# Two fetches per token, early row tables, a mean taken by linearity, an early third unit, and expert weights handed over in half units

**Profile.** One profiled execution on the slowest core, in us unless ns is written; L12 is line 12 of the kernel. 1 busy time (PEld: TensorE's weight loads), 2 busy tenths in 40 slices (PEclk: granted clock), 3 DMA queues, 4 the chain that ended last, 5 costly groups with the idle time before them and its releaser, 6 DMA issues.

```text
span 1642.0 us, 22903 instructions
## 1 busy us (share of the span) xinstructions
PE 1606.4 (98%) x8756; PEld 1414.5 (86%) x8756; DVE 1226.8 (75%) x1052; ACT 983.0 (60%) x821; POOL 82.6 (5%) x91
## 2 busy tenths in 40 slices
PE   8999999999999999999999999999999999999996
PEld 8999999999989998887888888888888888777775
DVE  4467554444454676998987888987888888989987
ACT  4453433333344536777776777776777776776763
POOL 1001111000020000000000000000000000110200
PEclk8999999999999998999999999999999999999999
DMA  9423444444444233999998999998999999999992
GB/s 300 145 88 135 154 147 143 145 153 153 146 161 142 90 135 108 357 373 363 382 380 320 382 368 375 391 368 326 371 378 381 380 364 362 359 377 373 369 363 73
DMA packets 226548, 446.62 MB, mean 272 GB/s; under 512 B 10530, under 2 KB 72688, under 8 KB 226416
## 3 DMA queue, kind: packets, MB, share of 16 engines
q1 hardware_dynamic: 223904, 434.16, 73.8%
q0 software_dynamic: 2560, 11.29, 1.8%
HBM read 439.90 MB, written 8.67 MB: 273 GB/s over the span
## 4 chain that ended last, share of the span: by engine, by line
PE 85%; DVE 7%; issue 3%; ACT 3%; DMA 2%; SPq 1%; DVEq 0%; ACTq 0%
PE ps L929 14%; PE ps L912 11%; PE ps L914 11%; PE ps L913 11%; PE ps L597 11%; PE ps L598 10%; PE ps L599 10%; DVE wlo L1263 3%; ACT whi L1004 2%; PE ps L888 1%; PE ps L942 1%; DMA raw<-in_moe_w_gate 1%; PE ps L629 1%; PE ps L670 1%; DMA raw<-in_moe_w_down 1%
## 5 line engine op out<-in xcount | busy, mean ns | idle before, releaser
L1263 DVE TENSOR_TENSOR wlo<-raw,whi 128x2048 fp32r<-128x2048 f32 x410 | 933.0, 2291 | 236.9 <-ACT whi L1004 235.1
L1004 ACT ACTIVATE whi<-raw 128x2048 fp32r<-128x2048 f32 x410 | 784.4, 1915 | 229.0 <-PE ps L599 85.1
L912 PE MATMUL ps<-whi,xg 128*128 128x512 f32 x896 | 357.3, 399 | 15.0 <-DVE wlo L1263 14.9
L914 PE MATMUL ps<-whi,xg 128*128 128x512 f32 x896 | 350.3, 391 | 0.0
L913 PE MATMUL ps<-wlo,xg 128*128 128x512 f32 x896 | 349.9, 391 | 0.0
L597 PE MATMUL ps<-xh,whi 128*128 128x320 f32 x832 | 260.2, 313 | 0.3
L598 PE MATMUL ps<-xl,whi 128*128 128x320 f32 x832 | 257.5, 310 | 0.0
L599 PE MATMUL ps<-xh,wlo 128*128 128x320 f32 x832 | 257.5, 309 | 0.0
L912 PEld LDWEIGHTS ps<-whi,xg 128*128 128x128 f32 x896 | 168.5, 188 | 57.6 <-DVE wlo L1263 19.7
L914 PEld LDWEIGHTS ps<-whi,xg 128*128 128x128 f32 x896 | 168.6, 188 | 36.5
L913 PEld LDWEIGHTS ps<-wlo,xg 128*128 128x128 f32 x896 | 168.9, 188 | 32.9
(11 more groups left out here) (292 smaller groups left out, 1385.9 us busy)
## 6 DMA issues: line engine op xcount, KB each, us to landing
raw<-in_moe_w_gate SPq DMA_DIRECT2D x112, 1024.0 KB, 7.6
raw<-in_moe_w_up SPq DMA_DIRECT2D x112, 1024.0 KB, 7.7
raw<-in_moe_w_down SPq DMA_DIRECT2D x112, 1024.0 KB, 7.2
raw<-in_w_in SPq DMA_DIRECT2D x24, 1024.0 KB, 5.5
raw<-in_ffn_w_gate SPq DMA_DIRECT2D x14, 1024.0 KB, 4.9
raw<-in_ffn_w_up SPq DMA_DIRECT2D x14, 1024.0 KB, 4.9
raw<-in_ffn_w_down SPq DMA_DIRECT2D x14, 1024.0 KB, 5.0
raw<-in_w_out SPq DMA_DIRECT2D x8, 1024.0 KB, 4.9
```

Of the source, the lines that this page charges most:

```text
L912: pe.matmul(bank[:], xh_k, wh, start=k == 0, stop=False)
L914: mm = pe.matmul(bank[:], xl_k, wh, start=False, stop=k == KT - 1)
L1004: act.activation(flat(whi, n, SPLIT), flat(raw, n, RAW), ACT.Copy).then_inc(hi_ready, 1)
L1263: dve.tensor_tensor(flat(wlo, n, SPLIT), flat(raw, n, RAW), flat(whi, n, SPLIT).bitcast(F32), ALU.subtract).then_inc(lo_ready, 1)
```

**Timings so far.**

- median of 3 runs: 1643.92 us (1641.44 to 1646.51)
- profiled execution: 1643.64 us, span 1642.0 us
- TensorE matmul busy: 1606.4 us, 98%
- TensorE weight load busy: 1414.5 us, 86%
- VectorE busy: 1226.8 us, 75%
- ScalarE busy: 983.0 us, 60%
- moved by DMA: 446.62 MB, mean 272 GB/s

**Task.**

```python
def _trunk(x, ...):
    for l in range(DEPTH):                       # DEPTH = 2, ALPHA = 4 ** 0.25
        m, nb, ns = _mixer(x, ...)
        x = _layer_norm(ALPHA * x + m, ln_mix_g[l], ln_mix_b[l])
        f = _swiglu(x, ...) if l % 2 == 0 else _moe(x, ...)
        x = _layer_norm(ALPHA * x + f, ln_ffn_g[l], ln_ffn_b[l])

def _layer_norm(x, g, b):
    mu = mean(x); var = mean((x - mu) ** 2)
    return (x - mu) * rsqrt(var + 1e-5) * g + b

def _moe(x, router, w_gate, w_up, w_down):       # D_FF = 3584, 8 experts
    top_v, top_i = top_k(x @ router, 2)
    combine = sum(one_hot(top_i, 8) * softmax(top_v)[..., None], axis=1)
    return sum(combine[:, e:e+1] * (silu(x @ w_gate[e]) * (x @ w_up[e])) @ w_down[e]
               for e in range(8))
```

**Modification.** Five parts:

- Experts' units are split and handed over in halves of 1024 columns. `hi_ready`, `lo_ready` and `unit_used` count in halves everywhere (the mixers and the dense part step by two and stay in whole units); loads still wait for a whole unit.
- Each token tile is fetched twice, not three times: the row and the gate of the last but one expert are put in place of the row that is missing. The second fetch follows the last parking directly, and each fetch of a tile has a semaphore of its own. The rows' tables are computed in the first pair (chunks 8 to 12), not in the last.
- The split of the third experts' unit goes ahead of the router's other work.
- The last two down units run column half by column half, after both are split, with the kept parts of `acc` put ahead of and between them.
- The last norm's mean comes from the sums of the addends: sums of `acc` and of the last expert's rows by accumulating outputs, then small matmuls with the gates. ScalarE sums the squares (`Square` with a bias of minus the mean); VectorE's `bn_stats` and `bn_aggr` go.

```diff
@@ gpsimd
             pool.wait_ge(rows_known, 1)
             fetch(0, y_1)
-            fetch(1, y_2)
             park(pairs, 0, last_parked)
             pool.wait_ge(last_parked, 16)
-            pool.wait_ge(combined, 2 * TT)
-            fetch(2, y_2)
-            pool.wait_ge(y_fetched[2], 16 * TT)
+            fetch(1, y_2)
+            for t in range(TT):
+                pool.wait_ge(y_fetched[1][t], 16)
@@ tensor, pair()
-                        pe.wait_ge(lo_ready, upto(n + 1, i, PER_PAIR))
                         for j in range(4):
                             k = 4 * half + j
+                            if j % 2 == 0:
+                                pe.wait_ge(lo_ready, upto(2 * n + j // 2 + 1, i, 2 * PER_PAIR))
...
-                        mm.then_inc(unit_used, 1)
+                            if j % 2:
+                                mm.then_inc(unit_used, 1)
+                    elif part == "down" and steps is FINAL and c == PC - 1:
+                        if half == 0:
+                            pe.wait_ge(m_hid, upto(PC + 1, i, PC))
+                            kept(0)
+                            kept(1)
+                            pe.wait_ge(job_read, upto(turned[c], i, PER_JOBS))
+                            last_down(i, U_MOE + unit)
@@ tensor
+            def last_down(i, n):
+                pe.wait_ge(lo_ready, upto(2 * (n + 2), i, 2 * PER_PAIR))
+                for d, cols in enumerate(HALVES):
+                    if d:
+                        kept(2)
+                    for k in range(4):
+                        for hT, ws in ((hT_hi, (whi, wlo)), (hT_lo, (whi,))):
+                            for w in ws:
+                                mm = pe.matmul(ps[4 + d][:], hT[:, (PC - 1) % 2, k, :],
+                                               slot(w, n + k // 2, SPLIT, 2)[:, k % 2, cols],
+                                               start=False, stop=k == 3 and hT is hT_lo)
+                    mm.then_inc(ys_done, 1)
+
+            def combine():
+                pe.wait_ge(ys_lo_ready, 1)
+                for t in range(TT):
+                    newest(0, t)
+                pe.wait_ge(sum_ready, 1)
+                for t in range(TT):
+                    tokens = slice(P * t, P * t + P)
+                    pe.matmul(ps[4][:, t:t + 1], gT_hi[:, tokens].bitcast(F32), ys_sum[:], start=True, stop=False)
+                    mm = pe.matmul(ps[4][:, t:t + 1], gT_lo[:, tokens].bitcast(F32), ys_sum[:], start=False, stop=True)
+                mm.then_inc(mean_tok, 1)
+                pe.wait_ge(ys_lo_ready, 2)
+                for t in range(TT):
+                    newest(1, t)
@@ scalar, round_unit (vector's rest_unit likewise, by hi_ready and lo_ready)
-                act.activation(flat(whi, n, SPLIT), flat(raw, n, RAW), ACT.Copy).then_inc(hi_ready, 1)
+                for h in range(2):
+                    act.wait_ge(unit_used, upto(2 * (n - SPLIT) + h + 1, i, 2 * per))
+                    act.activation(part(whi, n, SPLIT, h), part(raw, n, RAW, h), ACT.Copy).then_inc(hi_ready, 1)
@@ scalar, router (vector likewise: rest_unit ahead of the wait for lg_done)
+                round_unit(U_MOE + AHEAD)
                 for n, j in enumerate(XT_ORDER):
@@ scalar, final_norm
+                act.wait_ge(mean_ready, 1)
                 for t in range(TT):
-                    act.wait_ge(mv_ready, t + 1)
-                    act.activation(rs_tok[0:n, t:t + 1], mv[0:n, t, 1:2], ACT.Ln, bias=cst[0:n, 0:1]
+                    for d in range(2):
+                        act.wait_ge(r_tok, TT * d + t + 1)
+                        act.activation(hm[0:n, d, :], ps[OUT_BANKS[t][d]][0:n, :], ACT.Square,
+                                       bias=neg_mean[0:n, t:t + 1], accum_out=sq_sums[0:n, t, d:d + 1]).then_inc(sq_tok, 1)
...
@@ vector, rows_of_tokens
+                    step(dve.tensor_tensor(gate_1, gate_1, gate_6, ALU.add))
+                    step(dve.tensor_tensor(row_1, row_1, row_6, ALU.add))
@@ vector, pair()
                             if first:
                                 tables(c, step)
+                                rows_of_tokens(c - 8, step)
                             if last:
-                                rows_of_tokens(c, step)
-                                if 6 <= c < 6 + TT:
-                                    combine(0, y_1, c - 6)
-                                    combine(1, y_2, c - 6)
-                                elif 10 <= c < 12:
-                                    combine(2, y_2, c - 10)
-                                    if c == 11:
-                                        combine(2, y_2, 2)
+                                if 3 <= c < 3 + TT:
+                                    combine(0, y_1, c - 3)
+                                elif 9 <= c < 9 + TT:
+                                    combine(1, y_2, c - 9)
@@ vector, final_norm
-                        dve.bn_stats(stats[0:n, t, d, :], ps[OUT_BANKS[t][d]][0:n, :]).then_inc(z_ready, 1)
-                    dve.bn_aggr(mv[0:n, t, :], stats[0:n, t, :, :].rearrange("p a b -> p (a b)")).then_inc(mv_ready, 1)
+                dve.scalar_tensor_tensor(out=neg_mean[:], in0=ps[4][:, 0:TT], scalar=-1.0 / D, in1=acc_sum[:],
+                                         op0=ALU.mult, op1=ALU.add).then_inc(mean_ready, 1)
+                centered_rows(0)
                 for t in range(TT):
-                    spread_of(t)
-                    finished(t, spread)
+                    if t + 1 < TT:
+                        centered_rows(t + 1)
+                    finished(t)
```

More of the change, by code:

```diff
@@ L285, in hybrid_stream_step @@
         ctl = sbl("ctl", [1, 16], I32)
-        stats = sbl("stats", [P, TT, 2, 6])
-        mv = sbl("mv", [P, TT, 2])
         rs_tok = sbl("rs_tok", [P, TT])
+        acc_sum = sbl("acc_sum", [P, TT])
+        ys_sums = sbl("ys_sums", [P, 4])
+        ys_sum = sbl("ys_sum", [P, 1])
+        sq_sums = sbl("sq_sums", [P, TT, 2])
+        neg_mean = sbl("neg_mean", [P, TT])
+        eps_1 = sbl("eps_1", [P, TT])
         pick_g = x[:, :, :].rearrange("p k t -> p (k t)")[:, 2 * D:2 * D + TT * P].rearrange("p (t s) -> p t s", t=TT)
@@ L332, in hybrid_stream_step @@
             "job_done", "job_read", "m_silu", "m_hid", "hT_hi_ready"))
-        ys_ready, ys_hi_ready, ys_lo_ready = (sem(n) for n in ("ys_ready", "ys_hi_ready", "ys_lo_ready"))
+        ys_ready, ys_done, ys_hi_ready, ys_lo_ready = (sem(n) for n in (
+            "ys_ready", "ys_done", "ys_hi_ready", "ys_lo_ready"))
         y_parked, last_parked, rows_known, acc_ready, combined, acc_hi_ready, acc_lo_ready = (sem(n) for n in (
@@ L336, in hybrid_stream_step @@
             "acc_lo_ready"))
-        y_fetched = [sem(f"y_fetched{m}") for m in range(3)]
+        y_fetched = [[sem(f"y_fetched{m}_{t}") for t in range(TT)] for m in range(2)]
         gT_hi_ready = sem("gT_hi_ready")
-        r_tok, mv_ready, ln_tok, rs_ready, z_ready, y_ready, y_stored, stored = (sem(n) for n in (
-            "r_tok", "mv_ready", "ln_tok", "rs_ready", "z_ready", "y_ready", "y_stored", "stored"))
+        r_tok, sum_ready, mean_tok, mean_ready, sq_tok, ln_tok, rs_ready, z_ready = (sem(n) for n in (
+            "r_tok", "sum_ready", "mean_tok", "mean_ready", "sq_tok", "ln_tok", "rs_ready", "z_ready"))
+        y_ready, y_stored, stored = sem("y_ready"), sem("y_stored"), sem("stored")
         def slot(t, n, ring, a):
@@ L348, in flat, with part @@
             return t[:, (n % ring) * UNIT:(n % ring + 1) * UNIT]
+        def part(t, n, ring, h):
+            return flat(t, n, ring)[:, UNIT // 2 * h:UNIT // 2 * h + UNIT // 2]
         def upto(n, i, per):
@@ L611, in two_tiles @@
                         if j == KT - 1:
-                            mm.then_inc(unit_used if half else tile_done, 1)
+                            mm.then_inc(unit_used, 2) if half else mm.then_inc(tile_done, 1)
             def x_hi(k):
@@ L823, in dense_mixer @@
                             mm = split_product(ps[bank][:, 0:T], by_tile(n, KT, half), True, True)
-                            mm.then_inc(unit_used if half else tile_done, 1)
+                            mm.then_inc(unit_used, 2) if half else mm.then_inc(tile_done, 1)
                     n = U_FFN + 4
-                    pe.wait_ge(lo_ready, upto(n + 1, c, PER_CHUNK))
+                    pe.wait_ge(lo_ready, upto(2 * (n + 1), c, 2 * PER_CHUNK))
                     pe.wait_ge(d_added, upto(4, c, 8))
@@ L953, in pair @@
                             gather(c, bank)
[L955 to L981, removed]
@@ new lines, in _, with kept @@
+            HALVES = [slice(512 * d, 512 * d + 512) for d in range(2)]
+            def kept(t):
+                pe.wait_ge(acc_lo_ready, t + 1)
+                for d, cols in enumerate(HALVES):
+                    out = ps[OUT_BANKS[t][d]][:]
+                    pe.matmul(out, ident_r[:], acc_hi[:, t, cols], start=True, stop=False)
```

(85 more changed lines are left out.)

66 lines of the change are left out of this document (37 added, 29 removed).

**Effect.** New time over old: 0.9871, so faster.

The changed kernel takes 1622.41 us (1620.37 to 1623.64) against 1643.64 us before (1641.44 to 1646.51; each the median of four executions), a ratio of 0.9871, 95% interval 0.9854 to 0.9888. That is 21.2 us faster, about twice the forecast gain of 10 us, and outside the forecast range. The profiled executions have spans of 1621.3 and 1642.0 us.

What follows compares the result with a forecast made beforehand. It took TensorE as the bound of the steady experts' stage, with DMA just as full. Shorter waits (8 us), the stage's start (1) and the end (1) sum to 10 us: 1644 - 10 = 1634 us, range 1628 to 1642.

Steps and rivals of the forecast that it cites:

- The bound and the steady stage: Experts' steady stage: TensorE is the bound, busy 239.24 of 240 us, DMA just as full; halves can win nothing there.
- What can be won, TensorE's waits for `wlo`: Experts' stage, mostly the last pair: 13 waits shrink from 12.5 to about 4.5 us, 8 us off the path.
- How halves work: Experts' units: TensorE starts on half a unit 1.1 us sooner; part of the 8 us from shorter waits.
- The other changes on VectorE: Last pair: one addition at a time, three fewer in all, row tables moved away; part of the 8 us.
- The early third unit: Start of the experts' stage: splitting this unit early removes about 1 us of waiting.
- The end: Last products start up to 2 us later, VectorE saves about 1.5 us of statistics a tile; last `y_out` 1 us earlier.
- The risk named, VectorE setting the pace: Experts' units: VectorE falls behind 0.1 us on each of 336, about 1668 us; chance of slower by over 0.3%: 0.05.

**Why the prediction was wrong.**

The main cause of the 21.2 us is the handover of the experts' weights in half units. The kernel before with that part alone takes 1627.7 us, 16.4 us less than its reference; everything else of the change with whole units takes 1642.8 us, which cannot be told from the kernel before. In that kernel the rest of the change does gain in the last pair (9.7 us), but loses 4.9 us in the first pair and 6.6 us at a pause at the loop's back edge, which the kernel before does not have; halves take away the one loss and cut the other (below).

**The bound and the steady stage: right.** The prediction had TensorE as the bound in the steady stage and nothing to win there. Undisturbed chunks take 16.8 us in every kernel, and a steady stretch of 240 us is 239.24 busy before and after.

**What can be won, TensorE's waits for `wlo`: the right place, mis-sized twice.** (`wlo` is the part of a weight unit that VectorE gets by subtraction.) This is the step that failed: 8 us off the path were forecast for it. First, a wait was counted with the length that the list of waits gives, 12.5 us in 13 waits, but it costs more than that. Before, a wait of 1.6 us makes a chunk with two additions 1.9 us longer (18.7 against 16.8): the two matmuls around it start 1.95 us apart instead of 0.23, while the list counts only from the end of a record of 0.39 us. The wait of 2.5 us makes its chunk 4.4 us longer: after it eight matmuls start 0.43 us apart instead of 0.23, at a granted clock of 0.50, which is 1.6 us. Other chunks are 0.2 us longer with no listed wait (17.04 against 16.8). The last pair alone held 16.3 us and the first pair another 3.8. The Trainium skill ("TensorE: Matmul & The Clock Gate", section "Part 1: The HAM clock gate") gives 426.7 ns between matmuls of 512 columns at 1.2 GHz and 215.7 ns at 2.4 GHz; the slow step here, 0.43 us, agrees, and the fast one is longer, 0.23 us, so the measurement decides.

Second, the waits were forecast to shrink only to 4.5 us "because DMA is full in the last pair too". All 13 are gone; what stands now on an experts' unit is a new wait of 2.1 us at the back edge and 1.1 us at the last unit. DMA was not the cap it looked like: at a busy share of 1.02 it had moved 371 GB/s between 1380 and 1540 us, and with TensorE's gaps gone it moved 388 there. The rate followed the demand. What did hang on DMA was one wait, when six indirect fetches at once made a weight load take 16 to 17 us to land; with three at once, in the changed kernel and in the one with whole units and the tables late, no such wait stands.

**How halves work: only half told.** The prediction took 1.1 us off each stall, as TensorE starts on half a unit. The runs fit another view: what counts is the slack in front of VectorE. A unit lasts 2.7 us on TensorE and the ring of split weights holds three. With whole units ScalarE starts when the old unit is used up, needs 1.9 us, and VectorE 2.3; that leaves 1.2 us of the 5.4 us of two units for all other work, while a chunk's product of hidden rows (`hm`) takes 0.7 and an addition 1.3. A handover in halves at either end leaves about 3.1 us, at both ends 4.5 us by the same sum, an estimate from these durations. With TensorE starting on whole units but releasing halves the kernel takes 1625.5 us; with the start on halves but the release of whole units it takes 1623.4 us; with both, 1622.4. Of the 3.1 us that the first of them is slower, the back edge holds 2.7. A surplus that fits in the slack disappears, instead of being made 1.1 us shorter.

**The other changes on VectorE: overlap with the halves.** Fewer additions and moved tables win 9.7 us in the last pair with whole units, halves alone win 11.7 there, and both together win 16.3: some 5 us were there only once. What halves cannot take away is work: with halves alone a chunk with two additions takes 17.4 us, of which VectorE is busy 17.3, and with one addition it takes 16.8, VectorE busy 16.2. So in those chunks VectorE sets the pace, and spreading the additions is what brings the last 0.6 us of each. With whole units the early row tables cost the first pair 3.9 us; with halves they cost nothing.

**The early third unit: right in kind, too small, and not alone.** About 1 us was expected from splitting this unit ahead of the router's other work. A wait of 2.44 us stood there, and the first transposes of hidden rows come 2.8 us earlier. With the unit early but whole the wait is gone; with halves alone, and the unit not early, it is 0.53 us. So halves would have won most of it too.

**The end: wrong by its sign.** A gain of 1 us was expected. From the last transposes to the end it takes 29.0 us instead of 28.3, and with the old end put back the kernel takes 1622.2 us, no different from 1622.4. The saved statistics were priced rightly (1.5 us a tile), and the last products start 2.4 us later, where up to 2 was forecast; but VectorE then waits for the mean and for ScalarE's squares (0.67 us each plus 0.19 us to read the sum), and its first `y_out` comes 3.6 us later than before, counted from the last transposes.

**The risk named, VectorE setting the pace: did not come in the changed kernel.** Its busy time rose by 5.8 us in 240, not by 12, because halves back to back start 1.15 us apart. No chunk became longer, but for the first one behind the loop's back edge.

**Not foreseen: the loop's back edge.** The step between second and third pair takes 26.1 us in the changed kernel against 23.7, a loss of 2.4 us. ScalarE resumes 4 us late after jumping back, though the weights that it needs there had been asked for 25 us before, and a load takes 7.8 (median). The traces of the changed kernel and of all six variants show the pause (3.6 to 4.5 us), that of the kernel before does not. With whole units it costs 6.1 to 6.6 us, with halves but TensorE starting on whole units 5.1, with halves otherwise 2.1 to 2.5. Its cause is not shown; with the row tables back in the last pair, which changes VectorE's stream and not ScalarE's, it stayed. The Trainium skill ("Runtime: NRT & Kernel Launch", section "Instruction fetch mechanics") says that a taken branch out of the fetched window forces a fetch before execution goes on; the place of the pause fits that, but no run here shows that it is the reason.

**What to carry to other kernels.**

In a ring between engines, work out the slack: the time between a buffer's release and its next use, less the time through the engines in between. If it is smaller than the side work of the engine that also feeds the ring, hand over in halves at one end at least, and check that the engine's work of a whole round still fits in the round; halves cost one more fixed overhead per buffer (here 0.15 us on 2.3, less when back to back) and no memory. Price a wait of a busy TensorE at more than its length, and do not take a full-looking DMA as a cap while its rate has been seen higher elsewhere in the same trace.

**What the runs showed of the hardware.**

- In the experts' stage of the kernel before, gaps of 1.6, 2.25 and 2.44 us on TensorE left the granted clock at 1.00; after gaps of 2.54 us (before) and 4.19 us (whole units) 8 and 11 matmuls ran at a granted clock of 0.50.
- DMA at a busy share of 1.01 to 1.04 moved between 371 and 388 GB/s over stretches of 160 us or more, and 396 GB/s over a stretch of 20 us.
- At the back edge of the weight-loading loop no loads are issued for about 10 us in each kernel looked at (before: from 1116 to 1126 us; after: from 1108 to 1118). TensorE had no wait for weights there before; in the changed kernel, where ScalarE paused too, it had one of 2.13 us.
- Between traces of nearly the same code the clock in the router's part differed: 0.79, 0.86 and 0.93 over the same 24 us, and the gathers behind it started at 629.1, 627.3 and 626.6 us. A difference of that size in a single trace says nothing of a change.
